# The first pair of up tiles multiplied with x and with the mixer's output apart, and joined when the root is known

## The diff under test

Since up(x + out * root * gain) is up(x) + root * up(out * gain) column by column, pair 0 is multiplied twice: once with x (`x_hi`, `x_lo`), once with the unnormalised output times its gains (`out_hi`, `out_lo`), into four banks, and VectorE joins them with the first root. ScalarE and VectorE make these parts during the output projection. The filler matmuls (`keep_clock`) at this place go. Pair 1's first tile now takes the slices as they are staged; pair 2 uses banks 2 and 3. The 16 squares are summed four at a time in four strips of 32 columns of the array, in groups between the tiles, and the four strips are joined by one matmul (`four_total`) between the halves of pair 1's second tile. Pair 1's weight chunks are split during the staging; `ffn_pair(0)` splits none, and `ffn_pair(1)` splits those of pair 2. The diff, without declarations and buffer addresses:

```diff
...
+    def up_bank(r, v):
+
+        return bank[2 + v] if isinstance(r, int) and r == 2 else bank[(T_UP + v) % 2]
 
...
+            def x_high(k):
+
+                nc.scalar.activation(x_hi(k), x1[:, k, L:], ACT.Copy,
+                                     scale=par[:, G3 + k:G3 + k + 1]).then_inc(x_hi_ready, 1)
+
+                if j == 4:
+                    ae.wait_ge(x1_loaded, 64)
+                    ae.wait_ge(stored, 48)
+                if j >= 4:
+                    nc.scalar.activation(out_hi(j - 4), part[:, j - 4, L:], ACT.Copy,
+                                         scale=gains[:, j - 4:j - 3]).then_inc(out_hi_ready, 1)
+                    for k in ((2 * j - 8, 2 * j - 7) if j < 8 else (j,)):
+                        x_high(k)
+            for k in range(KM - 4, KM):
+                nc.scalar.activation(out_hi(k), part[:, k, L:], ACT.Copy,
+                                     scale=gains[:, k:k + 1]).then_inc(out_hi_ready, 1)
             root(2, L)
             hi_chunk(ae, 0, C_UP + 3)
             for k in range(KM):
                 ae.wait_ge(xt_ready, k + 1)
+                if k == 8:
+                    ae.wait_ge(x_late_used, 1)
                 nc.scalar.activation(h_hi[:, k, L:], x1[:, k, L:], ACT.Copy,
                                      scale=par[:, G3 + k:G3 + k + 1]).then_inc(h_hi_ready, 1)
-                ae.wait_ge(sq_used, 2 * KM + k - 1)
-                nc.scalar.activation(sq[:, k % 2, L:], x1[:, k, L:], ACT.Square).then_inc(sq_ready, 1)
+                if k >= 4:
+                    ae.wait_ge(sq_used, 2 * KM + 4 * (k // 4))
+                nc.scalar.activation(squares[k % 4][:, L:], x1[:, k, L:], ACT.Square).then_inc(sq_ready, 1)
+                if k in (6, 12):
+                    hi_chunk(ae, 0, C_UP + 4 + k // 8)
+            hi_chunk(ae, 0, C_UP + 6)
+            hi_chunk(ae, 0, C_UP + 7)
+            ae.wait_ge(sq_used, 3 * KM - 1)
+            ae.wait_ge(first_pair_read, 2)
+            nc.scalar.activation(sumsq[:, L:], bank[6][:, L:T], ACT.Copy).then_inc(four_sums_ready, 1)
             ae.dma_start(xscr, x1[:, :, N_META:]).then_inc(x_spilled, 16)
             root(3, L)
...
             def ffn_pair(r, p, last=False, first=False):
 
                 widths = [down_width(C_DOWN + j) if last else CW for j in range(4)]
-                hi_chunk(ae, r, C_UP + 4, widths[0])
                 if not first:
+                    hi_chunk(ae, r, C_UP + 4, widths[0])
                     gated_hi(r - 1)
-                hi_chunk(ae, r, C_UP + 5, widths[1])
-                if not first:
+                    hi_chunk(ae, r, C_UP + 5, widths[1])
                     ae.wait_ge(g_lo_ready, r)
                 conv_bias(r, p, 0)
-                hi_chunk(ae, r, C_UP + 6, widths[2])
+                if not first:
+                    hi_chunk(ae, r, C_UP + 6, widths[2])
                 ae.wait_ge(conv_ready, r + 1)
                 nc.scalar.activation(act[:, 0, :], act[:, 0, :], ACT.Silu).then_inc(silu_ready, 1)
-                hi_chunk(ae, r, C_UP + 7, widths[3])
+                if not first:
+                    hi_chunk(ae, r, C_UP + 7, widths[3])
                 conv_bias(r, p, 1)
 
             ffn_pair(0, 0, first=True)
             ae.wait_ge(x_spilled, 16)
-            with ae.Fori(0, FT // 2 - 1) as i:
+            ffn_pair(1, 1)
+            ffn_pair(2, 0)
+            with ae.Fori(1, FT // 2 - 1) as i:
                 ffn_pair(2 * i + 1, 1)
                 ffn_pair(2 * i + 2, 0)
...
+            def out_low(k):
+
+                dve.wait_ge(out_hi_ready, k + 1)
+                nc.vector.scalar_tensor_tensor(out_lo(k), part[:, k, L:], gains[:, k:k + 1], out_hi(k).bitcast(F32),
+                                               ALU.mult, ALU.subtract).then_inc(out_lo_ready, 1)
+
+            def x_low(k):
+
+                dve.wait_ge(x_hi_ready, k + 1)
+                nc.vector.scalar_tensor_tensor(x_lo(k), x1[:, k, L:], par[:, G3 + k:G3 + k + 1], x_hi(k).bitcast(F32),
+                                               ALU.mult, ALU.subtract).then_inc(x_lo_ready, 1)
+
+            X_LOW_IN = (5, 6, 7, 8, 9, 12, 13, 14, 15)
+            dve.wait_ge(gains_ready, 1)
             for j in range(KM):
                 dve.wait_ge(chunk_used, C_WOA + j + 1)
                 nc.vector.tensor_tensor(part[:, j, L:], bank[(T_WOA + j) % 2][:, L:T], part[:, j, L:],
...
                     conv_state()
                 if j < KM - 1:
                     lo_chunk(dve, nc.vector, lo_dve, 0, C_WOA + 4 + j)
+                if j >= 5:
+                    if j == 5:
+                        dve.wait_ge(stored, 48)
+                    out_low(j - 5)
+                if j in X_LOW_IN:
+                    x_low(X_LOW_IN.index(j))
             dve.wait_ge(o_ready, KM)
             add_squares(2 * KM, squares[(KM - 1) % 2], L)
+            for k in range(len(X_LOW_IN), KM):
+                x_low(k)
+            for k in range(KM - 5, KM - 2):
+                out_low(k)
             inv_rms(2, L)
+            lo_chunk(dve, nc.vector, lo_dve, 0, C_UP + 3)
+            out_low(KM - 2)
+            out_low(KM - 1)
 
...
-            dve.wait_ge(x1_loaded, 64)
             for k in range(KM):
                 residual(k)
                 if k >= 1:
                     residual_added(k - 1)
                 if k >= 3:
                     stage_hi_lo(k - 3)
+                if k in (9, 15):
+                    lo_chunk(dve, nc.vector, lo_dve, 0, C_UP + 4 + k // 10)
             residual_added(KM - 1)
             for k in range(KM - 3, KM):
                 stage_hi_lo(k)
-            lo_chunk(dve, nc.vector, lo_dve, 0, C_UP + 3)
+            lo_chunk(dve, nc.vector, lo_dve, 0, C_UP + 6)
+            dve.wait_ge(chunk_used, C_UP + 4)
+            for v in range(2):
+                st.link(nc.vector.tensor_tensor(up[:, 0, v, :], bank[4 + v][:, L:T], rms[:, L:], mul))
+                nc.vector.tensor_tensor(up[:, 0, v, :], up[:, 0, v, :], bank[2 + v][:, L:T],
+                                        ALU.add).then_inc(first_pair_read, 1)
+            lo_chunk(dve, nc.vector, lo_dve, 0, C_UP + 7)
             inv_rms(3, L)
+            dve.wait_ge(first_pair_read, 2)
 
...
-                nc.vector.tensor_tensor(up[:, p, v, :], bank[(T_UP + v) % 2][:, L:T], rms[:, L:],
-                                        mul).then_inc(up_ready, 1)
+                src = up[:, p, v, :] if isinstance(r, int) and r == 0 else up_bank(r, v)[:, L:T]
+                nc.vector.tensor_tensor(up[:, p, v, :], src, rms[:, L:], mul).then_inc(up_ready, 1)
...
-                lo_chunk(dve, nc.vector, lo_dve, r, C_UP + 4, widths[0])
                 if not first:
+                    lo_chunk(dve, nc.vector, lo_dve, r, C_UP + 4, widths[0])
                     gated(r - 1, 1 - p)
                 scaled_up(r, p, 0)
-                lo_chunk(dve, nc.vector, lo_dve, r, C_UP + 5, widths[1])
+                if not first:
+                    lo_chunk(dve, nc.vector, lo_dve, r, C_UP + 5, widths[1])
                 conv_taps(r, 0, p)
-                lo_chunk(dve, nc.vector, lo_dve, r, C_UP + 6, widths[2])
+                if not first:
+                    lo_chunk(dve, nc.vector, lo_dve, r, C_UP + 6, widths[2])
                 scaled_up(r, p, 1)
-                lo_chunk(dve, nc.vector, lo_dve, r, C_UP + 7, widths[3])
+                if not first:
+                    lo_chunk(dve, nc.vector, lo_dve, r, C_UP + 7, widths[3])
 
...
+            def first_pair(v, j, of_x):
+
+                if of_x:
+                    lo_wait(pe, 0, C_UP + 2 * v + j)
+                out = bank[(2 if of_x else 4) + v][:, L:T]
+                opens, closes = (8, 7) if of_x and v else (0, KM - 1)
+                s = (C_UP + 2 * v + j) % RING
+                for i, k in enumerate(HALF[j]):
+                    pe.wait_ge(x_lo_ready if of_x else out_lo_ready, k + 1)
+                    w_hi, w_lo = (w[:, s, i * P:(i + 1) * P] for w in (hi, lo))
+                    m_hi, m_lo = (x_hi(k), x_lo(k)) if of_x else (out_hi(k), out_lo(k))
+                    mm(out, w_hi, m_hi, start=(k == opens), stop=False)
+                    mm(out, w_hi, m_lo, start=False, stop=False)
+                    last = mm(out, w_lo, m_hi, start=False, stop=(k == closes))
+                return last
+
+            def four_squares(g):
+
+                pe.wait_ge(sq_ready, 2 * KM + 4 * g + 4)
+                for j in range(4):
+                    last = mm(bank[6][32 * j:32 * j + 32, L:T], con[:, ONE:ONE + 32], squares[j][:, L:],
+                              start=(g == 0), stop=(g == 3))
+                last.then_inc(sq_used, 4 if g < 3 else 3)
+
+            first_pair(0, 0, True)
             total(2, 2 * KM, L)
-            for cols in (P, 192, 256, 304, 352):
-                keep_clock(KEEP // 4, cols)
-
+            first_pair(0, 0, False).then_inc(chunk_used, 1)
+            first_pair(0, 1, True)
```

(83 more changed lines are left out.)

## What the kernel has to compute

```python
    mix = jnp.concatenate([a, p.astype(a.dtype)], axis=-1)
    x = x + _rmsnorm(jnp.einsum('btm,md->btd', mix, w_o), g_mix_post)
    f, new_conv = _conv_ffn(_rmsnorm(x, g_ffn_pre), conv_buf, w_up, conv_w, conv_b, w_down)
    x = x + _rmsnorm(f, g_ffn_post)
...
def _rmsnorm(x, g):
    xf = x.astype(jnp.float32)
    y = xf * lax.rsqrt(jnp.mean(xf * xf, axis=-1, keepdims=True) + RMS_EPS)
    return (y * g.astype(jnp.float32)).astype(x.dtype)
...
    h = jnp.einsum('btd,df->btf', x, w_up)
```

## Where the time went without the edit

| | |
|---|---|
| median of 3 | 1167.13 us (1166.75 to 1167.5) |
| profiled execution | 1166.15 us, span 1164.4 us, granted clock 0.998 |
| PE busy | 1148.1 us (99%) |
| DVE busy | 799.1 us (69%) |
| ACT busy | 529.3 us (45%) |
| chain that ended last | PE 94%, DVE 3%, ACT 1%, DMA 1% |
| L439 ACT hi<-raw, mean of one | 1034 ns |
| L447 DVE lo<-raw,hi, mean of one | 1198 ns |
| L1419 DVE up<-bank,rms | 426 ns |
| L845 ACT act<-up,par (bias) | 609 ns |
| L1430 DVE act<-up,par,act (tap) | 481 ns |
| L1433 DVE act<-act,cst (state) | 0.17 us |
| L866 ACT act<-act (silu) | 425 ns |

### One profiled run, no edit

How to read it: one execution, slowest core, us unless ns; L and a number is a source line. 1 busy time by engine, 2 the same in 40 slices (tenths; PEclk the granted TensorE clock), 3 DMA queues, 4 the chain that set the end, 5 groups by cost and what they waited for, 6 DMA issues and landing times.

```text
span 1164.4 us, 26058 instructions
## 1 busy us (share of the span) xinstructions
PE 1148.1 (99%) x9172; PEld 1115.7 (96%) x9172; DVE 799.1 (69%) x1505; ACT 529.3 (45%) x753; POOL 58.0 (5%) x82
## 2 busy tenths in 40 slices
PE   8999999999998999999999999999999999999997
PEld 7989999788996999999999999999999999999997
DVE  4667997785578777777777777777777444444443
ACT  7333333443346545455554545454555343433332
POOL 2730000033000000000000000000000000000000
PEclk9999999999999999999999999999999999999999
DMA  7677678979851655545555555555556766666651
GB/s 275 198 231 248 207 232 282 312 259 303 295 178 64 219 198 168 187 164 189 169 180 180 171 187 165 186 167 186 164 186 200 241 184 176 179 181 182 182 162 75
DMA packets 76856, 230.37 MB, mean 198 GB/s; under 512 B 9312, under 2 KB 24768, under 8 KB 75504
## 3 DMA queue, kind: packets, MB, share of 16 engines
q1 hardware_dynamic: 69392, 212.82, 57.1%
q10 hardware_dynamic: 4480, 9.01, 2.3%
q0 software_dynamic: 2944, 8.03, 2.1%
HBM read 223.25 MB, written 15.78 MB: 205 GB/s over the span
## 4 chain that ended last, share of the span: by engine, by line
PE 94%; DVE 3%; ACT 1%; DMA 1%; issue 0%; SPq 0%; DVEq 0%; ACTq 0%
PE bank L1528 30%; PE bank L1529 29%; PE bank L1531 29%; DMA raw<-in_w_ik 1%; PE bank L1725 1%; DVE lo L447 1%; PE bank L1749 1%; PE bank L1589 1%; ACT hi L439 0%; PE bank L1906 0%; DVE part L1388 0%; PE bank L1713 0%; PE bank L1852 0%; DVE h_lo L1398 0%; ACT h_hi L662 0%
## 5 line engine op out<-in xcount | busy, mean ns | idle before, releaser
L1528 PE MATMUL bank<-h_hi,hi 128*128 128x266 f32 (+1 forms) x2096 | 603.1, 288 | 0.9 <-DVE lo L447 0.8
L1531 PE MATMUL bank<-h_hi,lo 128*128 128x266 f32 (+1 forms) x2096 | 601.5, 287 | 0.0
L1529 PE MATMUL bank<-h_lo,hi 128*128 128x266 f32 (+1 forms) x2096 | 600.7, 287 | 0.0
L447 DVE TENSOR_TENSOR lo<-raw,hi 128x1024 fp32r<-128x1024 f32 (+2 forms) x362 | 431.7, 1198 | 221.4 <-ACT hi L439 202.4
L439 ACT ACTIVATE hi<-raw 128x1024 fp32r<-128x1024 f32 (+2 forms) x362 | 373.0, 1034 | 271.7 <-PE bank L1531 236.3
L1528 PEld LDWEIGHTS bank<-h_hi,hi 128*128 128x128 f32 x2096 | 395.9, 189 | 9.1 <-issue 7.8
L1529 PEld LDWEIGHTS bank<-h_lo,hi 128*128 128x128 f32 x2096 | 394.4, 188 | 0.2
L1531 PEld LDWEIGHTS bank<-h_hi,lo 128*128 128x128 f32 x2096 | 394.2, 188 | 0.0
L1529 PE MATMUL bank<-g_lo,hi 128*128 128x264 f32 x704 | 200.5, 285 | 0.0
L1531 PE MATMUL bank<-g_hi,lo 128*128 128x264 f32 x704 | 199.6, 284 | 0.0
L1528 PE MATMUL bank<-g_hi,hi 128*128 128x264 f32 x704 | 199.4, 283 | 0.0
(11 more groups left out here) (284 smaller groups left out, 607.3 us busy)
## 6 DMA issues: line engine op xcount, KB each, us to landing
raw<-in_w_up SPq DMA_DIRECT2D x176, 512.0 KB, 3.8
raw<-in_w_in SPq DMA_DIRECT2D x56, 512.0 KB, 4.9
raw<-in_w_down SPq DMA_DIRECT2D x64, 448.0 KB, 3.5
raw<-in_w_o SPq DMA_DIRECT2D x32, 512.0 KB, 5.2
raw<-in_w_down SPq DMA_DIRECT2D x32, 512.0 KB, 3.8
kscr<-in_cache_k SPq DMA_DIRECT2D x64, 128.0 KB
mixed<-kscr SPq DMA_DIRECT2D x8, 512.0 KB, 7.6
cache_ring<-kscr SPq DMA_DIRECT2D x8, 512.0 KB, 9.4
```

Source lines behind the costliest of these rows:

```text
L447: ops.tensor_tensor(lo[:, s, 0:width], raw[:, s, 0:width], hi[:, s, 0:width].bitcast(F32), ALU.subtract).then_inc(done, 1)
L1528: mm(out, w_hi, x_hi[:, k, first:], start=(opens and done == 0), stop=False)
L1529: mm(out, w_hi, x_lo[:, k, first:], start=False, stop=False)
L1531: last = mm(out, w_lo, x_hi[:, k, first:], start=False, stop=(closes and done == total))
```

## Forecast, written ahead of the run

TensorE was taken to bound the kernel; 2.5 us won, 5 us idle and 2 us for the second chunk gave about +5 us net. Forecast 1172.0 us, range 1168.5 to 1176.0; slower 0.78.

## On the chip

Change in run time: +0.85%.

The kernel became slower: 1176.52 us (median of 4, 1176.16 to 1177.34) against 1166.94 us; ratio 1.0085, 95% interval 1.0067 to 1.0102. The profiled execution took 1176.65 us, its span is 1174.6 us, 10.2 us longer than before.

A forecast was written before the change was run, and what follows sets the result against it.

The forecast's parts named there:

- the third pair's first chunk would be split behind the root: Before the third pair: its first weight chunk is split only after the new root and first pair's taps; TensorE stops.
- The chain was foretold as about 8 us: On ScalarE and VectorE, from the joined total through root, scaling, taps and silu to the chunk's low part: about 8 us.
- TensorE would stand about 5 us: Before the third pair: of about 8 us after the total, half a tile covers 3; TensorE stands still about 5 us.
- the foretold 5: Net change of the kernel's time: -2.5 + 5 + 2, about +5 us.
- the second chunk would cost another 2 us: In the third pair: the second chunk comes 5.0 us after the first, against 3.0 us of matmuls: 2 us more.
- 2 to 3 us would be won before: Up to the second pair's end, near 391 instead of 393.3, by filling TensorE's hole: 2 to 3 us won.
- The second root's logarithm was foretold near 388: Between the halves of the second pair's second tile: the joined total, which the root's logarithm follows, comes near 388 us.
- The strongest case against: Behind the new root: ScalarE and VectorE steps overlap so far that TensorE waits under 2 us; time 1165.0 us.

## Afterwards

### Why the prediction had the direction and not the size

**Main cause.** The change gives TensorE work for the hole ahead of the second root, and makes that root 14.1 us later: finished at 392.00 us of the span instead of 377.91. What comes behind it (scaling, taps, silu, gate, and by program order the split of the next weight chunks) is a chain of ScalarE and VectorE that in this program starts only with the root, and TensorE can go only two pairs ahead of it, or three with the third one's chunks split early. It stood still for 8.7 us before the third pair, 3.2 us of that since ScalarE waited in its program for the spill (the transfer of x to memory) ahead of the third pair's first chunk, and then ran 24 matmuls at half clock, 2.5 us more; 1.0 us had been won. The sum, 10.2 us, is the difference of the spans. Three runs carry it. With two thirds of the matmuls on the output half left out (7.9 us) the kernel still took 1174.89 us against 1176.52 (9.3 us more than the kernel before timed beside it, against 9.6), so the extra matmuls are not the cost. With the third pair's first chunks split around the root, and ScalarE's wait for the spill moved behind the third pair, TensorE entered the third pair without a stop and stood 4.0 us before the fourth, for a scaling 17 us behind the root: 1172.35 us. Up to 3.0 of these 4.0 us hang on a count in the program: the wait holds until the third pair's first tile is scaled, though the bank to be written was left by the second pair's first tile, scaled 8.6 us earlier. No run lowered that count. The plainest test is the third: with the root 2.0 us earlier, on top of the moved wait alone, TensorE started the third pair 2.0 us earlier in the stretch, its idle time fell from 5.2 to 2.7 us and the time from 1172.88 to 1170.58 us (6.6 and 5.0 us more than the kernel before timed beside each). So 2.0 of the 14.1 us were tested, one for one; the rest is read from the traces.

**That the third pair's first chunk would be split behind the root, and TensorE stop there: right.** The chain was foretold as about 8 us from the logarithm to the low part. With the spill's wait out of the way it measured 8.0 us (logarithm at 389.82, low part done at 397.86).

**That TensorE would stand about 5 us: too small, the term that was mis-sized.** It stood 8.7 us. The sum left out a wait in ScalarE's stream between the second bias and the chunk: for the spill of x, issued at 387.20 and landed 11.4 us later. In the kernel before it was issued at 373.76 and held nobody up in the trace; the later residual chain carried it into the path. Moving that wait behind the third pair brought the idle time to 5.2 us, the foretold value, and the time to 1172.88 us, 6.6 us more than the kernel before instead of the foretold 5. That the two numbers come so near is partly luck, since in that kernel too less was won than foretold, 1.6 us of slow clock were not in the sum, and the 2 us foretold for the second chunk did not show. Term by term, 2.5 us won, 5 idle, 2 for the second chunk and nothing for the clock were foretold; 1.0, 8.7, 0 and 2.5 were measured.

**The clock was not in the sum.** After the idle time the granted clock was 0.67 in 400 to 410 us, and 24 matmuls started 0.222 us apart instead of 0.1235: the lower level, 1.2 GHz, instead of 2.4. With filler matmuls in the idle time the granted clock there was 1.00. In the kernel before, the granted clock of 0.91 in 358 to 376 us, behind its own hole, was a warning that could have been read. The Trainium skill (TensorE: Matmul & The Clock Gate, section "Back-to-back issue gap") gives columns / 1.2 ns for the gap at the lower level and columns / 2.4 + 2.5 ns at the higher, for matmuls by themselves; for 266 columns these are, as estimates, 222 and 113 ns. This case agrees with the first, and its stream, which changes weights at each matmul, is 10 ns above the second.

**That the second chunk would cost another 2 us: hidden.** Its low part came at 405.2 us, before TensorE ended the first half at half clock (406.5). With the clock kept up by filler matmuls a wait of 1.0 us shows there, and the matmuls on that chunk began only 0.7 us sooner by the traces, counted from the end of the second pair; the kernel took 1175.70 us. The slow clock and this wait overlap; they do not add.

**That 2 to 3 us would be won before: it was 1.0 us.** The second root's logarithm was foretold near 388 and came at 389.56. The delay of the root adds up from the traces so: 4.3 us at the first root, mostly since VectorE makes the low parts of seven x slices and three output slices before it (finished at 358.74 against 354.42); 2.0 us more before the first residual slice (a chunk and two output slices); 3.0 us inside the residual chain (its last low part ends at 383.60 against 374.30), mostly two chunk splits of 1.2 us; 4.8 us from there to the logarithm. In that last part the copy of the strip sums waits 2.0 us for the join of the first pair, and the joining matmul for half a tile. Changing only these two, on top of the moved wait for the spill, is what brought the root 2.0 us earlier.

**The strongest case against, a time of 1165.0 us through overlap of ScalarE and VectorE**, did not occur: their steps form one chain, each starting within some 0.1 us of its releaser, except at the spill.

What stays open: whether the idea pays when the root comes no later than before. No run here had both halves of the first pair and an early root; the earliest one was still some 12 us late. Open too is what a lower count at the fourth pair's wait gives once the third pair's chunks are split early.

### What to carry to other kernels

Work moved ahead of a reduction fills a hole only if the reduction itself is not moved by it: read from the trace how far the matmul engine can run ahead of what waits for the result, here two to three pairs of tiles as programmed, and compare that with the delay of the reduction. When a change moves tiles to other banks, look again at the counts of the waits that guarded the old ones. When a stretch is shifted, follow every engine's program from there on, waits for transfers included; the spill's wait cost nothing until its issue slid by 13 us. Add the lower clock to a foretold idle time like the 8.7 us here, and do not add it to a wait that the slow stretch covers.

### What was not expected of the hardware

Four squares at a time in column strips cost about 0.7 us a group (the tile before ends its starts at 385.03, the next one starts at 385.83, less one interval of 0.12), over one and a half times one of the 16 squares before, which take about 0.45 us each. So, as an estimate, some 4 us of TensorE's work went (16 x 0.45 less 4 x 0.7), but TensorE was not what this stretch waited for, and the groups of four made ScalarE wait 3.5 us for the squares' buffers at one place. ScalarE's timeline of the changed kernel:

```profile
369.87 0.43 ACT L891 ACTIVATE sq<-mixed 128x266 f32<-128x266 f32 x1 [3.52 <-PE bank L1962]
```

The spill of 2112 KB took 10.3 us to land before and 11.4 after, with the weights' transfers beside it, and 13.9 in the run with the third pair's first chunks split around the root and the wait for the spill moved.
